# Feed-forward operands without the inverse norm, and a ring of five prepared weights in place of six

## The edit

The operand blocks are made as residual x norm weight alone, as soon as an output tile is there; the inverse is copied once to SBUF (`TOKENS`, 4 KB) and multiplied into gate and value when they are made. The first pair's products begin within the last tile's evictions, with the token sums and the spread between them. The ring has five slots in place of six.

```diff
 def pe_second_out():
     for f, t in enumerate(S_OUT):
-        pe_tile(t, HM, LM, made=(lambda k: m_low.at(2, k)) if f == 0 else None)
-    pe_stay_awake(8, 4)
-    pe_token_sums(3, 4, LAST.sq)
-    pe_stay_awake(5, 5)
-    pe_spread(3, LAST)
-    pe_stay_awake(13, 0)
+        if f < DT - 1:
+            pe_tile(t, HM, LM, made=(lambda k: m_low.at(2, k)) if f == 0 else None)
+    for k in range(DT):
+        last = pe_feature(t, k, HM, LM)
+        if k % 2 and k < DT - 1:
+            last.then_inc(*out_freed.up("mix", k))
...
 # act_second_out: after residual 6 the weights of pair 0, then
+            for k in BLOCKS[:-1]:
+                act_block_high(k)
...
 # dve_second_out
         dve_residual(t, f, at=LAST)
+        dve_block(f)
         dve_add_square(3, f, LAST.sq)
+    for k in BLOCKS[:4]:
+        dve_block_low(k)
     dve_last_residual(t, at=LAST)
+    dve_block(DT - 1)
     for h in range(2):
         dve_add_last_square(3, h, LAST.sq)
+    for k in BLOCKS[4:]:
+        dve_block_low(k)
+    dve_operand_sum(M4)
...
-NPAIR, NPROD, RING, HK, NPLAIN = D_FF // P, 7, 6, DT // 2, 2
+NPAIR, NPROD, RING, HK, NPLAIN = D_FF // P, 7, 5, DT // 2, 2
+BLOCKS = (0, 4, 1, 5, 2, 6, 3, 7)
+TOKENS = place("TOKENS", 103, [P, SEQ])
...
 def dve_block(f):
-    dve.scalar_tensor_tensor(RAW[c][:, :, i, :], LAST.x[:, f, :]..., col["norm2"][:, f:f + 1],
-                             ps[:, 6:8, :], ALU.mult, ALU.mult)
+    dve.wait_ge(*ev_dve.at(S_OUT[f]))
+    dve.tensor_scalar(RAW[c][:, :, i, :], LAST.x[:, f, :]..., col["norm2"][:, f:f + 1], None, ALU.mult)
...
 def pe_ffn():
-    for k in range(DT - 2):
-        for g in range(2):
-            pe_plain(0, g, k)
-    for g in range(2):
-        for k in range(DT - 2, DT):
-            pe_plain(0, g, k)
+    for i in range(0, DT, 2):
+        for g in (range(2) if i else (S_OUT[0] % 2, (S_OUT[0] + 1) % 2)):
+            for k in BLOCKS[i:i + 2]:
+                pe_plain(0, g, k)
+        if i == 0:
+            pe_token_sums(3, 4, LAST.sq)
+        elif i == 2:
+            pe_spread(3, LAST)
     for j in range(1, NPLAIN):
-        for o in range(4):
+        for o, ys in enumerate((range(2), range(2, 5), range(5, DT), ())):
...
+def act_inverse_by_token():
+    act.wait_ge(*spread_turned.at(3))
+    act.activation(TOKENS[:, :], pair(6), ACT.Copy)
...
 # dve_after: the seven-product pairs
     if o == M5:
         dve_add(j, "3+5", M5, CG[:, N2], ...)
+        dve_by_token(j, CG, "gate", 1, "3+5")
     elif o == M1:
         dve_add(j, "1+4-5", M1, CG[:, N1], ...)
         dve_add(j, "value", M1, CU[:, N2], ...)
+        dve_by_token(j, CU, "value", 0, "2+4")
+        dve_by_token(j, CU, "value", 1, "value")
         dve_product(j, 1)
     elif o == M7:
         dve_add(j, "gate", M7, CG[:, N1], ...)
+        dve_by_token(j, CG, "gate", 0, "gate")
...
+def dve_by_token(j, values, name, h, made):
+    dve.tensor_tensor(values[:, halves(h)], values[:, halves(h)], TOKENS[:, halves(h)], ALU.mult)
+def dve_plain(j, g, name, values):     # the two plain pairs, ahead of Silu and product
+    dve.tensor_tensor(values[:, :], pair(2 * g), TOKENS[:, :], ALU.mult)
```

More of the change, by code:

```diff
@@ L2999, in more @@
                     act_weight_high(0, o)
+                for k in BLOCKS[:-1]:
+                    act_block_high(k)
         act_out_tiles(S_OUT, 3, more, at=LAST)
+        act_block_high(BLOCKS[-1])
         act_root(3)
@@ L3040, in build @@
     WS = place("WS", 119.5, [P, DT, 2, P])
-    WSH, WSL = place("WSH", 83, [P, RING, HK, P], F32R), place("WSL", 95, [P, RING, HK, P], F32R)
-    WSR = place("WSR", 95, [P, RING, HK, P])
+    WSH, WSL = place("WSH", 83, [P, RING, HK, P], F32R), place("WSL", 93, [P, RING, HK, P], F32R)
+    WSR = place("WSR", 93, [P, RING, HK, P])
     B_AT = dict(zip((M2, M4, M1, M5, M3, M7, M6), (3, 19, 35, 51, 67, 175.5, 191.5)))
-    HC = [place(f"HC{c}", 3 + 32 * c, [P, 2, 2, HK, HALF], F32R) for c in range(2)]
+    HC = [place(f"HC{c}", 3 + 32 * c, [P, HK, 2, 2, HALF], F32R) for c in range(2)]
+    BLOCKS = (0, 4, 1, 5, 2, 6, 3, 7)
     HS = {o: place(f"HS{o}", B_AT[o], [P, 2, HK, HALF], F32R) for o in (M3, M7, M6)}
-    OPERAND = {M2: HC[0][:, 0], M4: HC[0][:, 1], M1: HC[1][:, 0], M5: HC[1][:, 1], M3: HS[M3][:, :], M7: HS[M7][:, :],
+    QUARTER = [[HC[c][:, :, n].rearrange("p k x t -> p x k t") for n in range(2)] for c in range(2)]
+    OPERAND = {M2: QUARTER[0][0], M4: QUARTER[0][1], M1: QUARTER[1][0], M5: QUARTER[1][1], M3: HS[M3][:, :], M7: HS[M7][:, :],
                M6: HS[M6][:, :]}
@@ L3053, in build @@
     A_OW = [[place(f"{n}{i}", kb, [P, SEQ], F32R) for n, kb in zip(("AH", "AL", "OWH", "OWL"), kbs)]
-            for i, kbs in enumerate(((115, 127.5, 135.5, 139.5), (51, 55, 59, 63)))]
+            for i, kbs in enumerate(((115, 127.5, 135.5, 139.5), (39, 47, 55, 63)))]
+    TOKENS = place("TOKENS", 103, [P, SEQ])
     ws_loaded, ws_sum, ws_high, ws_low, ws_used = (signal("ws_loaded"), signal("ws_sum"), signal("ws_high"), signal("ws_low"),
@@ L3141, in dve_block @@
         c, i = divmod(f, HK)
-        dve.scalar_tensor_tensor(RAW[c][:, :, i, :], LAST.x[:, f, :].rearrange("p (n t) -> p n t", n=2), col["norm2"][:, f:f + 1],
-                                 ps[:, 6:8, :], ALU.mult, ALU.mult).then_inc(*b_raw.up(f))
+        dve.wait_ge(*ev_dve.at(S_OUT[f]))
+        dve.tensor_scalar(RAW[c][:, :, i, :], LAST.x[:, f, :].rearrange("p (n t) -> p n t", n=2), col["norm2"][:, f:f + 1],
+                          None, ALU.mult).then_inc(*b_raw.up(f))
     def act_block_high(f):
@@ L3147, in act_block_high @@
         act.wait_ge(*b_raw.at(f))
-        act.activation(HC[c][:, :, 0, i, :], RAW[c][:, :, i, :], ACT.Copy).then_inc(*b_high.up("block", f))
+        act.wait_ge(*(out_freed.at("mix", 2 * i + 1) if i < HK - 1 else w_used.at(S_OUT[-1])))
+        act.activation(HC[c][:, i, :, 0, :], RAW[c][:, :, i, :], ACT.Copy).then_inc(*b_high.up("block", f))
     def dve_block_low(f):
@@ L3152, in dve_block_low @@
         dve.wait_ge(*b_high.at("block", f))
-        dve.tensor_tensor(HC[c][:, :, 1, i, :], RAW[c][:, :, i, :], HC[c][:, :, 0, i, :].bitcast(F32),
+        dve.tensor_tensor(HC[c][:, i, :, 1, :], RAW[c][:, :, i, :], HC[c][:, i, :, 0, :].bitcast(F32),
                           ALU.subtract).then_inc(*b_low.up("block", f))
@@ L3161, in dve_operand_sum @@
             dve.wait_ge(*b_low.at("block", DT - 1))
-            if o != M3:
-                dve.wait_ge(*b_sum.at(M3, 1))
+            if o != M4:
+                dve.wait_ge(*(spread_turned.at(3) if o == M3 else b_sum.at(M3, 1)))
         for i, c in enumerate(CHUNKS):
@@ L3190, in pe_plain @@
             pe.wait_ge(*b_low.at("block", k))
-        elif k == 0:
-            pe.wait_ge(*(product_made.at(j - 1, 1) if g else silu_made.at(j - 1)))
+        if k == 0:
+            pe.wait_ge(*(m_added.at(j - 1, "value" if g else "gate") if j else ev_dve.at(S_OUT[DT - 2:][(S_OUT[0] + g) % 2])))
         for m, (w, x) in enumerate(((WSH, 0), (WSH, 1), (WSL, 0))):
             for n in range(2):
-                last = pe.matmul(ps[:, 2 * g + n, :], w[:, q % RING, i, :], HC[c][:, n, x, i, :], start=(k == 0 and m == 0),
+                last = pe.matmul(ps[:, 2 * g + n, :], w[:, q % RING, i, :], HC[c][:, i, n, x, :], start=(k == 0 and m == 0),
                                  stop=(k == DT - 1 and m == 2))
@@ L3211, in pe_product @@
         elif j == NPLAIN:
-            pe.wait_ge(*(silu_made.at(j - 1) if o in (M3, M5) else product_made.at(j - 1, 1)))
+            pe.wait_ge(*m_added.at(j - 1, "gate" if o in (M3, M5) else "value"))
         else:
@@ L3250, in pe_ffn @@
     def pe_ffn():
-        for k in range(DT - 2):
-            for g in range(2):
-                pe_plain(0, g, k)
-        for g in range(2):
-            for k in range(DT - 2, DT):
-                pe_plain(0, g, k)
+        for i in range(0, DT, 2):
[6 more added lines that the diff above has]
+                pe_spread(3, LAST)
         for j in range(1, NPLAIN):
-            for o in range(4):
+            for o, ys in enumerate((range(2), range(2, 5), range(5, DT), ())):
                 for k in range(HK * (o % 2), HK * (o % 2 + 1)):
                     pe_plain(j, o // 2, k)
-                pe_y(j - 1, 2 * o)
-                pe_y(j - 1, 2 * o + 1)
+                for n in ys:
+                    pe_y(j - 1, n)
         for j in range(NPLAIN, NPAIR):
@@ L3291, in act_out_high @@
         act.activation(buffers(j)[2][:, :], OW[:, :], ACT.Copy).then_inc(*ow_high.up(j))
+    def act_inverse_by_token():
+        act.wait_ge(*spread_turned.at(3))
+        act.activation(TOKENS[:, :], pair(6), ACT.Copy).then_inc(*scale_copied.up("tokens"))
     def act_silu(j):
[L3294 to L3297, removed]
+        act.wait_ge(*m_added.at(j, "gate"))
+        act.activation(CG[:, :], CG[:, :], ACT.Silu).then_inc(*silu_made.up(j))
     def act_silu_half(j, h):
-        act.wait_ge(*m_added.at(j, "3+5" if h else "gate"))
```

(27 more changed lines are left out.)

## The program it belongs to

```python
x = x + mix                                   # mix = (...) @ w_out
h = rms_norm_2(x, norm2[l])                   # x * rsqrt(mean(x*x) + EPS) * norm2
gate, up = jnp.split(h @ w_ffn_in[l], 2, axis=-1)
x = x + (jax.nn.silu(gate) * up) @ w_ffn_out[l]
return rms_norm_2(x, final_norm)              # D_FF = 2816
```

## The kernel as it stood

| what | before |
|---|---|
| median of three runs | 2328.36 us |
| the profiled execution's own time | 2330.41 us |
| its span | 2329.1 us |
| TensorE (PE) busy | 2259.8 us, 97% |
| VectorE (DVE) busy | 1406.4 us, 60% |
| ScalarE (ACT) busy | 1047.6 us, 45% |
| GpSimd (POOL) busy | 986.7 us, 42% |
| granted TensorE clock | 0.992 |
| in the loop: sum of weights, POOL, mean of one | 1296 ns |
| in the loop: rounding of weights, ACT, mean of one | 630 ns |
| in the loop: remainder of weights, POOL, mean of one | 1294 ns |
| in the loop: remainder of the output weight, POOL, mean of one | 2401 ns |
| in the loop: residual add of 128x1024, DVE, mean of one | 1221 ns |

### One profiled run, no edit

One profiled execution on the slowest core, in us unless ns is written; L12 is line 12 of the kernel. 1 busy time (PEld: TensorE's weight loads), 2 busy tenths in 40 slices (PEclk: granted clock), 3 DMA queues, 4 the chain that ended last, 5 costly groups with the idle time before them and its releaser, 6 DMA issues.

```text
span 2329.1 us, 29683 instructions
## 1 busy us (share of the span) xinstructions
PE 2259.8 (97%) x11338; PEld 1795.2 (77%) x11338; DVE 1406.4 (60%) x1799; ACT 1047.6 (45%) x1661; POOL 986.7 (42%) x674
## 2 busy tenths in 40 slices
PE   5999999999999999999999999999999999999998
PEld 4888755478888888866688677888878888888887
DVE  5256578668885275258845662342876666666665
ACT  5323265488884264357634462322433333333335
POOL 1111288646652138853122111122365556655561
PEclk9999999999999999999999999999999999999999
DMA  8255400010003133220031311131111111111111
GB/s 318 78 155 159 121 1 5 4 35 1 1 1 118 37 130 109 73 73 8 31 109 43 126 37 37 37 118 44 48 55 55 55 55 52 46 49 55 55 55 73
DMA packets 156385, 154.74 MB, mean 66 GB/s; under 512 B 12550, under 2 KB 141620, under 8 KB 154324
## 3 DMA queue, kind: packets, MB, share of 16 engines
q1 hardware_dynamic: 156244, 152.84, 21.2%
HBM read 128.05 MB, written 20.97 MB: 64 GB/s over the span
## 4 chain that ended last, share of the span: by engine, by line
PE 85%; ACT 5%; DVE 4%; issue 3%; DMA 1%; POOL 1%; SPq 0%; ACTq 0%; DVEq 0%; POOLq 0%
PE ps L256 30%; PE ps L3219 16%; PE ps L3236 9%; PE ps L1946 6%; PE ps L1366 3%; PE ps L1377 2%; PE ps L1165 2%; PE ps L2256 2%; PE ps L2239 2%; PE ps L2225 2%; PE ps L1188 2%; PE ps L1175 1%; PE ps L1348 1%; ACT B_PR L1249 1%; DMA MKW<-in_ada_w 1%
## 5 line engine op out<-in xcount | busy, mean ns | idle before, releaser
L243 POOL TENSOR_TENSOR WL<-WR,WH 128x1024 fp32r<-128x1024 f32 (+2 forms) x71 | 164.9, 2323 | 662.1 <-ACT WH L238 661.9
L256 PE MATMUL ps<-HH,WH 128*128 128x512 f32 (+2 forms) x880 | 281.5, 401 | 0.4 <-issue 0.4
L256 PE MATMUL ps<-HL,WH 128*128 128x512 f32 (+2 forms) x880 | 274.3, 393 | 0.0
L256 PE MATMUL ps<-HH,WL 128*128 128x512 f32 x848 | 264.0, 393 | 0.0
L3435 DVE TENSOR_TENSOR XF<-ps,XF 128x1024 f32<-128x1024 f32 x160 | 191.8, 1220 | 28.4 <-PE ps L3236 21.7
L3219 PE MATMUL ps<-HC,WSH 128*128 128x512 f32 x640 | 197.1, 389 | 0.0
L256 PEld LDWEIGHTS ps<-HL,WH 128*128 128x128 f32 (+2 forms) x880 | 164.7, 187 | 38.1
L256 PEld LDWEIGHTS ps<-HH,WH 128*128 128x128 f32 (+2 forms) x880 | 161.1, 188 | 38.4 <-issue 5.4
L256 PEld LDWEIGHTS ps<-HH,WL 128*128 128x128 f32 x848 | 160.9, 190 | 34.5
L3136 POOL TENSOR_TENSOR WSL<-WSR,WSH 128x512 fp32r<-128x512 f32 x100 | 131.5, 1315 | 106.1 <-ACT WSH L3130 106.1
L3130 ACT ACTIVATE WSH<-WSR 128x512 fp32r<-128x512 f32 x100 | 62.9, 629 | 218.6 <-POOL WSR L3118 218.6
(11 more groups left out here) (476 smaller groups left out, 5354.8 us busy)
## 6 DMA issues: line engine op xcount, KB each, us to landing
WS<-in_w_ffn_in SPq DMA_DIRECT2D x44, 512.0 KB, 5.1
MKW<-in_ada_w SPq DMA_DIRECT2D x32, 512.0 KB, 4.2
spill<-X SPq DMA_DIRECT2D x3, 4096.0 KB, 13.8
OW<-in_w_ffn_out SPq DMA_DIRECT2D x22, 512.0 KB, 3.7
WR<-in_w_in SPq DMA_DIRECT2D x19, 512.0 KB, 3.9
WR<-in_even_w_in SPq DMA_DIRECT2D x17, 512.0 KB, 4.2
AWK<-in_ada_w SPq DMA_DIRECT2D x8, 1024.0 KB, 9.6
X<-spill SPq DMA_DIRECT2D x2, 4096.0 KB, 13.2
```

The lines of the kernel that those rows point to most:

```text
L243: pool.tensor_tensor(low[:, :, :], raw[:, :, :], high[:, :, :].bitcast(F32), ALU.subtract).then_inc(*w_low.up(t))
L256: last = pe.matmul(ps[0:w.out, 2 * s + h, :], wt[:, k, :], x[:, k, halves(h)], start=(k == 0 and n == 0), stop=(k == w.kt - 1 and n == len ...
```

## Measured

Change in run time: +4.9%.

The changed kernel takes 2443.36 us (median of four runs, 2440.47 to 2448.48) against 2328.73 us before, a ratio of 1.0493 with an interval of 1.048 to 1.0505. It is 115 us slower, where 43 us was forecast.

The account below looks back on a forecast made before the run. The prediction took TensorE to bound the whole stretch: 2328.4 us, less 8 at the turn, plus 50 of waits in the loop, plus 1 at the plain products, gives 2371 us, range 2347 to 2390.

Parts of the forecast that it names:

- The gap at the turn is worth 8 us.: At the turn to the feed-forward, TensorE goes on at once with operands not waiting for the inverse; 8 us gained.
- the 3 us forecast: At the turn, token sums and spread placed between products cost TensorE about 3 us.
- 1 us was put down for the plain products: In the plain products ahead of the seven-product loop, the change may lose 1 us more.
- The added multiply ahead of the first residual add eats 0.3 us of slack.: In each loop round, another VectorE multiply of 0.69 us against 0.3 us slack; alone 0.4 us a round, 2323 us total.
- Five slots put the preparation of the weights on the path, by GpSimd's order and then ScalarE's.: In the loop, M6 waits for M1's end, M4 for M7, M1 for M3; ScalarE copies M3, M5 after new M7.
- TensorE waits 2.8 us a round.: In the loop, 60 matmuls fill 13.6 of about 16.3 us; TensorE waits some 2.8 us in 18 rounds, 50 us.
- The way through the weights: In each round from the end of M1, weight preparation, copies, add, multiply and residual add: about 16.3 us with hand-overs.

## Review

### Why the prediction was wrong

The direction was right, the size was not: 43 us was forecast and 115 us came, outside the range of 2347 to 2390 us. **The main cause of the 115 us is the way from the end of product M1 to the third output product of each round, which TensorE waits out: it grew from 13.4 us (1966.32 to 1979.73) to 19.0 us (1975.06 to 1994.09), and VectorE's chain in it grew most.** That chain runs from the end of M1 to the rounding of the second half of silu(gate) x value. It has grown from 5.3 to 10.5 us: three new multiplies, 2.0 us, and 3.2 us because four operations on two SBUF operands are held up by GpSimd, whose work the ring of five moves into just that stretch. Behind it the new multiply ahead of the first residual add costs 0.7 us, less 0.2 us of slack. That is 5.6 us a round; 18 rounds took 648.9 us in place of 541.3, 107.6 us more or 6.0 us each. GpSimd's queue ends only 0.5 us ahead of that chain, so it would have held up the round nearly as long by itself: without the chain ScalarE could have rounded weight M1 at 1984.94 in place of 1986.06, 1.1 us earlier (an estimate from the two rows). Of the rest of the 110.3 us between the two profiled executions, 7.3 us come behind the last of these rounds.

- *The gap at the turn is worth 8 us.* As it stands, no: the kernel gains 2.2 us there, and has lost them again by the third output product of the first round of the loop. With six slots and all else of the change it gained 8.3 us, so the size was right for the operands and wrong for the whole. The reading behind it was loose, as the gap of 10.4 us before held the token sums (1.95 us) and the spread (1.09 us) too; moved between products they took 2.5 us of TensorE's time, near the 3 us forecast. What gives 6 us back is the ring, where 1 us was put down for the plain products: in ScalarE's order the second weight of the second pair stands ahead of the copy of the inverse, and with five slots it waits for a slot. The rows of ScalarE in the changed kernel, then its copy of the inverse with six slots:

```profile
1644.39 0.63 ACT L3143 ACTIVATE WSH<-WS 128x512 fp32r<-128x512 f32 x1 [8.45 <-PE ps L3210]
1644.92 1.01 ACT L3312 ACTIVATE TOKENS<-ps 128x1024 f32<-128x1024 f32 x1
```

```profile
1636.71 1.03 ACT L3311 ACTIVATE CG<-ps 128x1024 f32<-128x1024 f32 x1 [1.04 <-PE ps L406]
```

  The first multiply by the inverse follows only at 1651.48, where with six slots it came at 1644.96, and TensorE waits 4.46 us.
- *The added multiply ahead of the first residual add eats 0.3 us of slack.* Right: with it moved behind the adds the kernel took 2428.77 us, 15 us less than the changed one, and the distance from first to third output product fell from 7.79 to 7.10 us. The slack was 0.2 us rather than 0.3: where the third output product waits it starts 1.28 us behind the start of the add, and before it started 1.49 us behind it.
- *Five slots put the preparation of the weights on the path, by GpSimd's order and then ScalarE's.* Right: the kernel before with a ring of five and nothing else took 2405.48 us, 78 us more, and in it ScalarE stood 0.49 us idle for GpSimd's sum of weight M1 (1973.28).
- *TensorE waits 2.8 us a round.* This is the step that failed. The way through the weights, from the end of M1 to the third output product, was put at 16.3 us and took 18.9 us (1975.17 to 1994.09), so a round lost 5.6 us there in place of 2.8. Its first part, to the end of GpSimd's sum of weight M1, was added up from times without VectorE beside it, 8.2 us; it took 9.8 us. Then comes a wait of 1.1 us that was put at nothing: ScalarE rounds the second half of the product ahead of weight M1, and that half comes at the end of VectorE's chain. The last part took 8.0 us, as forecast. The three other new multiplies had no term at all. VectorE was busy for 302.83 of 490 us (62%) before, yet from the end of M1 to the end of the product's second half it is now busy almost without a break, 10.4 us. TensorE's idle time came at the first output product, 3.1 us, for the high part of the product, and at the third, 0.5 us in every other round.
- *Held up by GpSimd* was not thought of, though the rows of the kernel before have it: products and low parts took 1.3 us when GpSimd ran and 0.7 us when not. It is shown by taking the work away: with one GpSimd instruction of that stretch, the remainder of the output weight, cut to one column, 2.4 us of its work, the kernel took 2409.48 us, 34 us less; the scaling fell from 2.18 to 1.22 us and the product from 1.75 to 0.68 us. With a second one cut, scaling and low part both took 0.69 us. The Trainium skill, SBUF — State Buffer, section "Who interferes with whom", says that a VectorE instruction with two SBUF inputs contends with a GpSimd instruction that reads SBUF, and one with at most one SBUF input, outside the 2-port modes, doesn't; section "SBUF: two separate sides" calls it an exclusive lock held for the whole instruction. The trace agrees: the scaling begun at 1979.94 ended at 1982.12, 0.55 us behind the end of GpSimd's remainder at 1981.57, and the add from PSUM took 0.67 us beside that same remainder.
- *The two halves of the change.* The whole change with six slots (its multiplies reading another operand of the same shape) still took 2397.28 us: 70 us more than before, though its turn gained 8.3 us, and its 18 rounds took 617.8 us in place of 541.3, 76 us for the multiplies alone. Each half lengthens VectorE's chain (to 8.1 us with the ring alone, where GpSimd's queue ended later still, and to 7.7 us with the multiplies alone), and before there were 0.2 us to spare; so either is slow by itself. Together they lose 33 us less than the sum of both. In each alone TensorE waits 2 us ahead of the third output product, with slow matmuls behind it in the open: 9 and 13 rounds were 1.6 us longer for them, some 35 us.
- *The slow clock.* The granted clock fell to 0.50 (1.2 GHz) behind the wait of 3.1 us, and first looked like 2 us a round. It cost little there, some 0.35 us in every other round, in which the slow matmuls outlast what runs beneath them (36.05 us against 35.7): with TensorE kept busy in the wait by 12 small matmuls, the third output product came no earlier behind the first (7.83 us against 7.79) and the kernel took 2466.39 us, since idle time and slow matmuls had only moved to where nothing hides them.

Open is how much the chain would lose were GpSimd wholly silent in it: with two of its instructions cut the product still took 1.60 us, as the next had moved up. Open is also how much of the loss is VectorE's chain without GpSimd's queue behind it, as cutting GpSimd's work shortened both.

### What to carry to other kernels

Before adding work to an engine with idle time, list what it does between the last producer and the next wait of the bottleneck engine, and read the slack there: 0.2 us of slack decided here, not a busy share of 62%. Where two engines race to the same wait, as VectorE and GpSimd do here with 0.5 us between them, shortening VectorE's part alone would give 1.1 us of 5.6, by the estimate above. A buffer taken from a ring moves a whole engine's work to a later time; ask what it will then run beside, and give VectorE's operations on two SBUF operands the length that they have beside GpSimd. A slow stretch of TensorE is a cost only if nothing longer runs beneath it.

### What the runs showed of the hardware

- A 128x512 operation of VectorE on two SBUF operands takes 0.69 us alone, 1.3 us beside single GpSimd instructions, and 1.6 to 2.3 us when GpSimd works back to back; GpSimd's take 1.7 us in place of 1.3 in the same stretch. They look to take turns, instruction by instruction: the three operations begun at 1979.94, 1982.04 and 1983.74 each ended 0.54 to 0.55 us behind a GpSimd instruction. An operand broadcast from a 128x128 tile is no way around it: the product behind it took 1.60 us, and two such multiplies 2.08 us, with GpSimd beside them.
- Behind idle stretches of 2.1 us ahead of the third output product the clock was 0.53 in one window (TensorE kept busy in the other wait) and 1.00 in another (1972.80 to 1975.00, six slots), with the same wait; of such rounds some were 1.6 us longer than others in every kernel that had that wait (13 of 18 with six slots, 9 of 17 with the ring of five alone).
